# Three experts' rows stay on chip in a hybrid-attention and mixture-of-experts layer

## The chip, the cores and the metric

The kernel runs on one core of one Trainium2 chip. The metric is the device time of one execution in microseconds, as the median of a few runs. One execution was profiled as well; the profile gives the span from its first to its last instruction, with every instruction and transfer in it. Engines are called PE (TensorE), DVE (VectorE), ACT (ScalarE), POOL (GpSimd) and SP (the sync engine, which here only issues transfers).

## The reference, cut to what matters

One layer over 512 tokens (and 16 meta tokens) of width 1024, all in float32. The first half is attention in two head groups with one output projection; the change leaves its arithmetic alone. The second half is a mixture of 32 experts:

```python
u = rmsnorm(h, g_ffn).reshape(B * L, D)
group_logits = (u @ w_group + b_group).astype(jnp.float32)
...
top_v, top_i = lax.top_k(within, TOP_K)               # 2 of the 8 experts of the best of 4 groups
w_sel = jax.nn.softmax(top_v, axis=-1) * p_sel
combine = jnp.sum(jax.nn.one_hot(e_idx, N_EXPERTS, dtype=jnp.float32) * w_sel[..., None], axis=1)
for e in range(N_EXPERTS):
    hid = jax.nn.silu(u @ w1[e]) * (u @ w3[e])        # 1024 -> 256
    y = y + combine[:, e:e + 1] * (hid @ w2[e])       # 256 -> 1024
return h + y.reshape(B, L, D)
```

So each token gets the rows of exactly two experts, each times its own weight, added to its residual row.

## The kernel before, in words

Each engine has its own instruction list, written out by hand, and semaphores order them. The kernel runs projections, a first attention (8 heads), an up-projection, a second attention, the output projection with the router, and then the experts.

**Around the experts.** Tokens lie in four tiles of 128. The router makes, for each token, two expert numbers and two weights (`coef`, DVE, `weigh`), and a rank of the token in each expert. An expert has 64 slots. From the ranks PE builds index tables; POOL then gathers an expert's token rows from DRAM (`h_rows`) into one of two buffers (L840). The first gather waits for the store of the last row tile (L823).

**One expert on PE.** `turn_gathered` (L2085, through `turn_rows`, L2062) transposes the gathered rows, with a stride of eight columns; `expand` (L2094) multiplies them with w1 and w3; `turn_hidden` (L2108) transposes the hidden rows; `contract` (L2119) multiplies with w2, one expert later. ACT copies, applies silu and copies the result rows to `yh` (`store_rows`, L1206); DVE scales the transposed rows (`dve_turned`, L1643) and multiplies the gate (`dve_gate`, L1653). The loop is L2136. While the first gather is under way, PE runs filler matmuls (`keep_warm`, L2134).

**Weights.** An expert has 3 MB: w1, w3, w2 of 1 MB each. SP issues their loads in one queue, into a ring of seven slots. Slots come free as areas of the earlier stages do, so the first seven experts are loaded in pieces (L622 to L636), the last 1 MB of them, w2 of expert 6, when the routing tables that lie in its place have been read (`tables_read`). From expert 7 on, the loads of w1 and w3 wait until PE has finished the products of the expert seven places before (`h13_done`, L641), those of w2 until its contraction (`y_done`, L648). SP handles these in order: what it waits for holds back everything that is behind it.

**The end.** POOL scatters an expert's rows to DRAM (`y_rows`, L827), four gathers late (LAG); the row of token and choice goes to a place of its own, so that the two rows of a token lie side by side. When all 32 have been scattered (L673), SP loads four tiles of row pairs (`yg`, 1 MB each, L675). DVE adds the two rows, each times its weight, to the residual (L1691 to L1699: eight additions of 1024 columns), and SP stores each tile when it is made (L678). If an expert has more than 64 tokens, a slow path behind a branch runs after the loop; in the profile it isn't taken.

**Two places further ahead.** POOL masks the attention's probabilities and sums squares (`mask_probs`, L756); between its two passes it makes bfloat16 copies for the second attention (`narrow_mla`, L749), which PE waits for at L2018 before it goes on at L1926. ACT splits the output weights (`split_high`, L1092), whose second half lies in the ring's second slot.

Of the kernel before, what the change touches and what calls it, by code (L numbers as in the profile page):

```python
# [19 lines left out]
F32 = mybir.dt.float32  # L20
# [8 lines left out]
P = 128  # L29
# [39 lines left out]
ROUTE = NG + NE  # L69

# [77 lines left out]
def build(nc, a, out, slots=SLOTS):  # L148
# [20 lines left out]
    with ExitStack() as ctx:  # L169
# [71 lines left out]
        yg = [place(f"yg{t}", [P, 2, D], F32, r_qk + 8192 * t) for t in range(NT)]  # L241
# [6 lines left out]
        r_moe = r_u + 512  # L248
        assert r_qk + 2 * SLOT <= r_moe
# [132 lines left out]
        fb_scale = place("fb_scale", [slots, 1], F32, r_tri + 384)  # L382
        fb_pair = new("fb_pair", [slots, 1], I32)
# [23 lines left out]
        x_in = [sem(f"x_in{t}") for t in range(NT + 1)]  # L407
# [53 lines left out]
        yg_in = [sem(f"yg_in{t}") for t in range(NT)]  # L461
        first_added, out_made, out_stored = sem("first_added"), sem("out_made"), sem("out_stored")
# [7 lines left out]
        w2_v = a["w2"][0].rearrange("e (m p) n -> e p m n", p=P)  # L470
# [110 lines left out]
        def _(sp):  # L581

            sp.dma_start(xm[:, :], a["meta_tokens"]).then_inc(x_in[MT], 16)
            sp.dma_start(x[:, 0, :], x_tiles[0]).then_inc(x_in[0], 16)
            for t in range(1, NT):
                sp.dma_start(x[:, t, :], x_tiles[t]).then_inc(x_in[t], 16)
# [46 lines left out]
            load_expert(5, 5)  # L633
            sp.dma_start(w13[6][:, 1, :, :], w3_v[6]).then_inc(w13_in[6], 16)
            sp.wait_ge(tables_read, 1)
            sp.dma_start(w2s[6][:, :, :], w2_v[6]).then_inc(w2_in[6], 16)  # L636
# [14 lines left out]
            for e in range(RING, NE):  # L651
                load_w13(e)
                if e > RING:
                    load_w2(e - 1)
            load_w2(NE - 1)
# [16 lines left out]
            for b in range(2):  # L672
                sp.wait_ge(y_stored[b], 16 * NE // 2)  # L673
            for t in range(NT):
                sp.dma_start(yg[t][:, :, :], y_tiles[t]).then_inc(yg_in[t], 16)  # L675
# [6 lines left out]
        def _(pool):  # L682
# [123 lines left out]
            mask_probs(0)  # L806
            for n, u in enumerate(up_units[:-1]):
                narrow_mla(n, u)
# [11 lines left out]
            pool.wait_ge(idx_made, 1)  # L820

# [27 lines left out]
            for e in range(NE - LAG, NE):  # L849
                scatter_rows(e)  # L850

# [47 lines left out]
        def _(act):  # L899
# [23 lines left out]
            for j, t in enumerate(TOKEN_TILES):  # L923
                r = rows(t)
                src = xm[:, :] if t == MT else x[:, t, :]
                act.wait_ge(x_in[t], 16)
# [165 lines left out]
            def split_high(c):  # L1092

                act.wait_ge(wo_in[c // HALF_K], 16)
                act.activation(wo_hi[c // HALF_K][:, c % HALF_K, :], wo_chunk(c), ACT.Copy, scale=g_mix[:, c:c + 1]
# [110 lines left out]
            def store_rows(e):  # L1206
                b = e % 2
                act.wait_ge(y_done, e + 1)
                if e >= 2:

                    act.wait_ge(y_stored[b], 16 * (e // 2))
                act.activation(yh[b][:, :], ps[:, 6 + b, :], ACT.Copy).then_inc(y_copied, 1)  # L1212

            for e in range(NE):
                copy_hidden(e)
                silu(e)
                if e >= 1:
                    store_rows(e - 1)
            store_rows(NE - 1)
# [3 lines left out]
            with act.If(tripped > 0):  # L1223
                for b in range(2):
                    act.wait_ge(y_stored[b], 16 * NE // 2)
# [11 lines left out]
        def _(dve):  # L1237
# [403 lines left out]
            dve.sem_inc(tables_read, 1)  # L1641
# [18 lines left out]

            dve_turned(0)
            for e in range(NE):
                if e < NE - 1:
                    dve_turned(e + 1)
                dve_gate(e)

# [527 lines left out]
```

## Time and profile before

| | us |
|---|---|
| median of 3 runs (lowest to highest) | 648.66 (647.96 to 650.04) |
| the profiled execution | 650.51 |
| its span, first to last instruction | 648.9 |
| PE busy in it | 583.6 (90%) |
| DVE busy | 238.5 (37%) |
| ACT busy | 226.8 (35%) |
| POOL busy | 137.7 (21%) |

The mean granted TensorE clock was 0.959 of full speed. Of the chain that ended last, PE has 80%, transfers 7% and DVE 6%; "issue" is time in which an engine waited for nothing that the profile shows, 4% of it. Matmuls are pipelined, so PE's busy share is not a share of its peak. Float32 matmuls stand in the profile as two instructions each.

### The profile page before, as it was taken

To read this page: it belongs to the slowest core of one execution; us is meant where nothing else is said; L and a number is where in the kernel's file an instruction comes from. 1 tells how busy PE (TensorE), PEld (TensorE's weight loads), DVE (VectorE), ACT (ScalarE), POOL (GpSimd) and SP (SyncE) were. 2 spreads that over 40 slices of the span, in tenths; PEclk is the share of its full clock that TensorE was granted. 3 is DMA by queue.
4 is the path that set the end of the run, shared out by engine and by line. 5 is a ranking of instruction groups with operands and counts; after the bars stand their busy time and mean duration, and the time that the engine had idled before them with its cause. 6 is when DMAs were issued, how large, how long until landed. Compare 5 with 4: busy or idle time off the path is not lost.

```text
span 648.9 us, 9042 instructions
## 1 busy us (share of the span) xinstructions
PE 583.6 (90%) x3499; PEld 399.1 (62%) x3499; DVE 238.5 (37%) x552; ACT 226.8 (35%) x431; POOL 137.7 (21%) x224
## 2 busy tenths in 40 slices
PE   8799999998999997999999959999999997768840
PEld 7688778895666563666888626555565555445520
DVE  3644335234554864385736711111111110011106
ACT  6725415252645443774515602112212121111110
POOL 8100001110232211234300011332223331222110
PEclk9799799998999997999999989999999999999995
DMA  8910000007000004000878597999999999999939
GB/s 254 388 63 1 0 2 0 1 2 277 1 1 1 0 5 135 1 2 0 321 286 365 205 349 272 367 392 384 394 377 385 382 388 391 389 389 398 371 108 348
DMA packets 35820, 136.16 MB, mean 210 GB/s; under 512 B 8808, under 2 KB 10904, under 8 KB 26816
## 3 DMA queue, kind: packets, MB, share of 16 engines
q1 hardware_dynamic: 29536, 124.92, 50.7%
q0 software_dynamic: 5664, 8.55, 4.3%
q10 hardware_dynamic: 576, 2.10, 0.8%
q8 instruction: 29, 0.48, 0.3%
q14 instruction: 15, 0.12, 0.1%
HBM read 131.28 MB, written 12.65 MB: 222 GB/s over the span
## 4 chain that ended last, share of the span: by engine, by line
PE 80%; DMA 7%; DVE 6%; issue 4%; ACT 2%; SPq 1%; POOL 0%; ACTq 0%; POOLq 0%; DVEq 0%
PE ps L2104 18%; PE ps L1775 16%; PE ps L2129 9%; PE ps L1961 5%; PE ps L1851 5%; PE ps L2066 5%; PE ps L1906 5%; PE ps L1950 5%; DMA w_in_ffcq<-in_w_in 2%; DMA yg<-y_rows 2%; PE ps L2116 2%; DMA h_rows<-x 2%; PE ps L1926 1%; DMA xg<-h_rows,idx 1%; PE ps L1711 1%
## 5 line engine op out<-in xcount | busy, mean ns | idle before, releaser
L2104 PE MATMUL ps<-w,xt 128*64 128x256 f32 x1024 | 120.0, 388 | 18.3 <-issue 17.1
L2104 PEld LDWEIGHTS ps<-w,xt 128*64 128x64 f32 x1024 | 78.0, 140 | 69.3 <-issue 39.8
L1649 DVE TENSOR_TENSOR xt<-ps,g_ffn_c 128x512 f32<-128x512 f32 x32 | 22.1, 692 | 206.8 <-PE ps L2066 206.8
L2129 PE MATMUL ps<-w,hT 128*64 128x512 f32 x256 | 61.8, 604 | 0.0
L1195 ACT ACTIVATE hsb<-ps,row_scale 128x256 f32<-128x256 f32 x32 | 15.2, 474 | 130.8 <-PE ps L2104 130.8
L840 POOL DMA_INDIRECT xg<-h_rows,idx x32 | 30.4, 949 | 116.5 <-PE ps L2066 109.5
L830 POOL DMA_INDIRECT y_rows<-yh,idy x32 | 32.7, 1022 | 77.7 <-ACT yh L1212 77.7
L770 POOL TENSOR_SCALAR_AFFINE_SELECT probT<-probT 128x128 f32<-128x128 f32 (+2 forms) x80 | 23.5, 312 | 92.2 <-ACT probT L1115 91.5
L1961 PE MATMUL ps<-probT,vals 128*128 128x512 f32 (+4 forms) x160 | 42.6, 410 | 0.0
L1950 PE MATMUL ps<-qT,kT 68*128 68x400 f32 (+9 forms) x160 | 42.1, 407 | 0.0
L2066 PEld LDWEIGHTS ps<-ident,xg 64*128 64x128 f32 x256 | 30.6, 199 | 17.5 <-issue 17.5
L2066 PE MATMUL ps<-ident,xg 64*128 64x64 f32 x256 | 35.0, 278 | 5.1 <-DMA xg<-h_rows,idx 5.1
L1576 DVE TENSOR_REDUCE nmax<-ps 128x1 f32<-128x528 f32 (+1 forms) x64 | 27.9, 498 | 27.2 <-PE ps L1927 27.2
L1212 ACT ACTIVATE yh<-ps 128x512 f32<-128x512 f32 x32 | 19.1, 597 | 50.7 <-PE ps L2129 50.7
L1950 PEld LDWEIGHTS ps<-qT,kT 68*128 68x128 f32 (+1 forms) x160 | 26.8, 190 | 14.5 <-issue 7.7
L1961 PEld LDWEIGHTS ps<-probT,vals 128*128 128x128 f32 x160 | 26.8, 190 | 13.9 <-issue 7.1
L1565 DVE RECIPROCAL sums_s<-sums_s 128x512 f32<-128x512 f32 x8 | 26.8, 3351 | 21.8 <-ACT mixT L1125 21.8
L2129 PEld LDWEIGHTS ps<-w,hT 128*64 128x64 f32 x256 | 15.6, 136 | 24.1 <-issue 24.1
L1115 ACT ACTIVATE probT<-ps 128x416 f32<-128x416 f32 (+1 forms) x48 | 25.1, 540 | 4.6 <-PE ps L1950 4.4
L747 POOL CAST kTb<-kT 68x1024 bf16<-68x1024 f32 (+1 forms) x5 | 4.4, 887 | 97.4 <-PE ps L1775 85.2
L1124 ACT ACTIVATE sums_s<-ps 64x512 f32<-64x512 f32 x16 | 9.5, 592 | 37.7 <-PE ps L1961 37.6
L1711 PE MATMUL ps<-onesb,identb 128*128 128x512 bf16 x83 | 21.8, 404 | 0.8 <-DVE over L1639 0.8
(309 smaller groups left out, 940.7 us busy)
## 6 DMA issues: line engine op xcount, KB each, us to landing
w<-in_w SPq DMA_DIRECT2D x96, 1024.0 KB, 26.1
yg<-y_rows SPq DMA_DIRECT2D x4, 1024.0 KB, 7.8
x<-in_x SPq DMA_DIRECT2D x4, 512.0 KB, 5.5
w_in_v<-in_w_in SPq DMA_DIRECT2D x1, 2048.0 KB, 12.3
w_in_k<-in_w_in SPq DMA_DIRECT2D x1, 2048.0 KB, 17.3
w_in_q<-in_w_in SPq DMA_DIRECT2D x1, 2048.0 KB, 22.0
w_oa<-in_w_o SPq DMA_DIRECT2D x1, 2048.0 KB, 8.8
w_ob<-in_w_o SPq DMA_DIRECT2D x1, 2048.0 KB, 8.3
```

Source lines behind the costliest of these rows:

```text
L830: pool.indirect_dma_start(out=y_halves, out_offset=bass.IndirectOffsetOnAxis(ap=idy[:, e:e + 1].bitcast(U32), axis=0), in_=yh[e % 2][:, :] ...
L840: pool.indirect_dma_start(out=xg[e % 2][:, :, :].rearrange("p k n -> p (k n)"), out_offset=None, in_=h_rows, in_offset=bass.IndirectOffset ...
L1576: dve.tensor_reduce(nmax[g % 2][:, i:i + 1], max_scores(i), X, ALU.max, negate=True).then_inc(maxed, 1)
L1711: pe.matmul(ps[:, bank, :], identb[:, :], onesb[:, :].unsqueeze(1).to_broadcast([P, 4, P]), start=True, stop=True)
L1775: ins = pe.matmul(ps[0:unit_rows(u), n % 4, 0:w], ua[:, k, unit_cols(u)], wa[b][:, k, 0:w], start=(k == 0 and p == 0), stop=(k == DK - 1 a ...
L1851: ins = pe.matmul(ps[:, bank + q, :], m[:, k, i * P:(i + 1) * P], w[:, k, q * 512:(q + 1) * 512], start=(n == 0 and k == 0), stop=(n == 2 ...
L1906: ins = pe.matmul(ps[:, b0 + j, 0:nn], src[:, k, block_cols(t) if kind == "kv" else cols(t)], w[:, k, j * nn:(j + 1) * nn], start=(k == 0) ...
L1950: ins = pe.matmul(ps[:, b, c0:c0 + wide], kT[0:depth(g), h, block_cols(j)], qT[0:depth(g), h, q0:], start=True, stop=True)
L1961: ins = pe.matmul(ps[:, OUT, q0:SEQ], value(j, g % H), probT[g % 2][:, b, c0:c0 + SEQ - q0], start=(j == 0), stop=(j == 3))
L2066: ins = pe.transpose(ps[:, b, k * slots:(k + 1) * slots], src[:, k::DK], ident[half, half])
L2104: ins = pe.matmul(ps[j * slots:(j + 1) * slots, 2 + b, 0:F], xt[b][:, k, :], w13[s][:, j, k, :], start=(k == 0), stop=(k == DK - 1))
L2129: ins = pe.matmul(ps[q * slots:(q + 1) * slots, 6 + b, :], hT[b][:, m, :], w2s[s][:, m, q * 512:(q + 1) * 512], start=(m == 0), stop=(m == ...
```

## The change: what it does

The rows of the last three experts (29, 30, 31) are no longer scattered and loaded again.

- DVE makes the weights of these experts (`kept_coef`) and, for each token, its slot in them (`rank_code`). After expert 0's products PE turns the weights into slot order (`slot_coefs`); only when DVE has copied them out is `tables_read` signalled. So w2 of expert 6 is now loaded behind w1 and w3 of expert 7.
- One-hots of token by slot are built by DVE (`keep_hot`), turned by PE (`turn_kept`) and copied by ACT (`keep_comb`) in experts 28 to 30.
- The kept rows, times their weights, are split into a high part (ACT) and a remainder (DVE, `split_rows`). After the last contraction PE multiplies the one-hots with both parts (`combine`), into PSUM banks 0 to 7, four tiles of two banks each; a matmul covers 64 rows of contraction, one half of the array.
- The pair loads wait for the scatters of the 29 other experts. Places without a row must now read as zero: POOL clears `y_rows` with a 4 MB store after the first masking pass, and ACT's first `split_high` waits for it, as the zeros lie in its place.
- Of the eight additions DVE does five; three (tile 2's second row, both of tile 3) PE does with diagonal matrices of the weights that POOL makes (`combine_loaded`, float32). DVE then adds each tile's PSUM sum (`add_kept`).
- The last 1 MB before expert 7's loads (w3 of expert 6) waits until the first two gathers have landed.
- w2 is laid out with two neighbouring rows in a partition, so that each partition's part is 8 KB in one piece instead of two of 4 KB; PE's transposes then take every other hidden column.
- The filler matmuls before the first expert go from 18 to 16.

The diff, cut; names of semaphores that only change are left out (`x_in` becomes `tile_in`, which now counts both the input tile and the row pairs).

```diff
+KEPT = 3
+SENT = NE - KEPT
+BY_PE = [(NT - 2, 1), (NT - 1, 0), (NT - 1, 1)]
...
-yg = [place(f"yg{t}", [P, 2, D], F32, r_qk + 8192 * t) for t in range(NT)]
...
+yg = [place(f"yg{t}", [P, 2, D], F32, ring + 8192 * t if t < NT - 1 else r_moe) for t in range(NT)]
...
+kept_coef = late_new("kept_coef", [P, NT, 2, KEPT])
+kept_rank = late_new("kept_rank", [P, NT, 2, KEPT])
+rank_one = late_new("rank_one", [P, NT, 2])
+kept_at = ring + 3 * SLOT
+kept_hot = [place(f"kept_hot{b}", [P, NT, 2 * slots], F32, kept_at + 2048 * b) for b in range(KEPT)]
+comb = [place(f"comb{b}", [P, SEQ], F32R, kept_at + 6144 + 2048 * b) for b in range(KEPT)]
+y_hi = [place(f"y_hi{b}", [P, D // 2], F32R, kept_at + 12288 + 2048 * b) for b in range(KEPT)]
+y_lo = [place(f"y_lo{b}", [P, D // 2], F32R, kept_at + 18432 + 2048 * b) for b in range(KEPT)]
+zeros = place("zeros", [P, D], F32, ring + SLOT)
+coef_diag = [place(f"coef_diag{n}", [P, P], F32, r_moe + 8192 + 512 * n) for n in range(len(BY_PE))]
...
-w2_v = a["w2"][0].rearrange("e (m p) n -> e p m n", p=P)
+w2_v = a["w2"][0].rearrange("e (p m) n -> e p m n", m=FK)
...
     load_expert(5, 5)
+    for b in range(2):
+        sp.wait_ge(xg_in[b], 16)
     sp.dma_start(w13[6][:, 1, :, :], w3_v[6]).then_inc(w13_in[6], 16)
-    sp.wait_ge(tables_read, 1)
-    sp.dma_start(w2s[6][:, :, :], w2_v[6]).then_inc(w2_in[6], 16)
...
         load_w13(e)
         if e > RING:
             load_w2(e - 1)
+        else:
+            sp.wait_ge(tables_read, 1)
+            sp.dma_start(w2s[6][:, :, :], w2_v[6]).then_inc(w2_in[6], 16)
     load_w2(NE - 1)
...
-        sp.wait_ge(y_stored[b], 16 * NE // 2)
+        sp.wait_ge(y_stored[b], 16 * ((SENT + 1 - b) // 2))
     for t in range(NT):
-        sp.dma_start(yg[t][:, :, :], y_tiles[t]).then_inc(yg_in[t], 16)
+        sp.dma_start(yg[t][:, :, :], y_tiles[t]).then_inc(tile_in[t], 16)
...
     mask_probs(0)
+    step(pool.memset(zeros[:, :], 0.0))
+    pool.dma_start(y_rows.rearrange("(p r) d -> p r d", p=P),
+                   zeros[:, :].unsqueeze(1).to_broadcast([P, 2 * SEQ // P, D])).then_inc(y_zeroed, 16)
     for n, u in enumerate(up_units[:-1]):
         narrow_mla(n, u)
...
-    for e in range(NE - LAG, NE):
+    for e in range(NE - LAG, SENT):
         scatter_rows(e)
+    for n, (t, k) in enumerate(BY_PE):
+        pool.wait_ge(h13_done, SENT - 1)
+        pool.tensor_scalar(coef_diag[n][:, :], ident[:, :], coef[:, t, k:k + 1], None, ALU.mult
+                           ).then_inc(diag_made, 1)
...
+        if e >= SENT:
+            k = e - SENT
+            act.activation(y_hi[k][:, :], ps[:, 6 + b, :], ACT.Copy, scale=slot_coef[:, k:k + 1]
+                           ).then_inc(y_copied, 1)
+            return
         if e >= 2:
...
+    def keep_comb(k):
+        act.wait_ge(kept_turned, k + 1)
+        act.activation(comb[k][:, :], ps[:, (SENT - 1 + k) % 2, :], ACT.Copy).then_inc(comb_made, 1)
     for e in range(NE):
         copy_hidden(e)
         silu(e)
         if e >= 1:
             store_rows(e - 1)
+        if SENT - 1 <= e < NE - 1:
+            keep_comb(e - SENT + 1)
...
     weigh(LAST)
-    dve.sem_inc(tables_read, 1)
+    dve.tensor_tensor(kept_coef[:, :, :, :], ehots[:, :, :, SENT:],
+                      coef[:, :, :].unsqueeze(3).to_broadcast([P, NT, 2, KEPT]), ALU.mult
+                      ).then_inc(coefs_made, 1)
+    step(dve.tensor_scalar(rank_one[:, :, :], ranks_all[:, :, :], 1.0, None, ALU.add))
+    step(dve.tensor_tensor(kept_rank[:, :, :, :], ehots[:, :, :, SENT:],
+                           rank_one[:, :, :].unsqueeze(3).to_broadcast([P, NT, 2, KEPT]), ALU.mult))
+    step(dve.tensor_tensor(rank_code[:, :, :], kept_rank[:, :, 0, :], kept_rank[:, :, 1, :], ALU.add))
+    step(dve.tensor_scalar(rank_code[:, :, :], rank_code[:, :, :], -1.0, None, ALU.add))
...
+    def keep_hot(k):
+        if k == 0:
+            dve.wait_ge(y_done, SENT - 3)
+        for t in range(NT):
+            ins = dve.tensor_scalar(kept_hot[k][:, t, :].rearrange("p (q s) -> p q s", q=2),
+                                    iota_f[:, :].unsqueeze(1).to_broadcast([P, 2, slots]),
+                                    rank_code[:, t, k:k + 1], None, ALU.is_equal)
+        ins.then_inc(kept_made, 1)
+    def split_rows(k):
+        e = SENT + k
+        dve.wait_ge(y_copied, e + 1)
+        dve.scalar_tensor_tensor(out=y_lo[k][:, :], in0=ps[:, 6 + e % 2, :], scalar=slot_coef[:, k:k + 1],
+                                 in1=y_hi[k][:, :].bitcast(F32), op0=ALU.mult, op1=ALU.subtract
+                                 ).then_inc(y_split, 1)
     dve_turned(0)
     for e in range(NE):
         if e < NE - 1:
             dve_turned(e + 1)
         dve_gate(e)
+        if e == 0:
+            dve.wait_ge(coefs_turned, 1)
+            dve.tensor_copy(slot_coef[:, :], ps[:, COUNT, NE:NE + KEPT]).then_inc(tables_read, 1)
+        if SENT - 2 <= e < NE - 2:
+            keep_hot(e - SENT + 2)
+        if e == SENT + 1:
+            split_rows(0)
...
+    def add_rows(t, parts=2):
+        dve.wait_ge(tile_in[t], 32)
+        for k in range(parts):
+            step(dve.scalar_tensor_tensor(out=x[:, t, :], in0=yg[t][:, k, :], scalar=coef[:, t, k:k + 1],
+                                          in1=x[:, t, :], op0=ALU.mult, op1=ALU.add))
+    def add_kept(t):
+        dve.wait_ge(combined, t + 1)
+        dve.tensor_tensor(x[:, t, :], x[:, t, :], pair(2 * t, D), ALU.add).then_inc(out_made, 1)
+    add_rows(0)
+    split_rows(1)
+    split_rows(2)
+    add_rows(1)
+    add_rows(2, 1)
     for t in range(NT):
-        dve.wait_ge(yg_in[t], 16)
-        for k in range(2):
-            if k == 1:
-                dve.wait_ge(first_added, t + 1)
-            ins = dve.scalar_tensor_tensor(out=x[:, t, :], in0=yg[t][:, k, :],
-                                           scalar=coef[:, t, k:k + 1], in1=x[:, t, :], op0=ALU.mult,
-                                           op1=ALU.add)
-            ins.then_inc(out_made if k == 1 else first_added, 1)
+        add_kept(t)
...
-                    ins = pe.matmul(dst, w[:, j, k, m * P:(m + 1) * P], src[:, k, :], start=(k == 0),
+                    ins = pe.matmul(dst, w[:, j, k, m::FK], src[:, k, :], start=(k == 0),
...
+        if e > SENT:
+            pe.wait_ge(comb_made, e - SENT)
...
+        if e == 1:
+            pe.wait_ge(tables_read, 1)
         for m in range(FK):
-            ins = pe.transpose(turned_hidden(b)[:, m, :], hsb[b][:, m * P:(m + 1) * P], ident[:, :])
+            ins = pe.transpose(turned_hidden(b)[:, m, :], hsb[b][:, m::FK], ident[:, :])
...
+        if e - 2 >= SENT:
+            pe.wait_ge(y_split, e - 1 - SENT)
...
+    def slot_coefs():
+        pe.wait_ge(coefs_made, 1)
+        for t in range(NT):
+            for k in range(2):
+                ins = pe.matmul(ps[:, COUNT, NE:NE + KEPT], slot_hot[:, t, k, :], kept_coef[:, t, k, :],
+                                start=(t == 0 and k == 0), stop=(t == NT - 1 and k == 1))
+        ins.then_inc(coefs_turned, 1)
+    def turn_kept(k):
+        pe.wait_ge(kept_made, k + 1)
+        for t in range(NT):
+            ins = pe.transpose(ps[:, (SENT - 1 + k) % 2, t * P:(t + 1) * P], kept_hot[k][:, t, :], ident[:, :])
+        ins.then_inc(kept_turned, 1)
     pe.wait_ge(over_made, 1)
-    keep_warm(7, 18)
+    keep_warm(7, 16)
...
+            slot_coefs()
+        if SENT - 1 <= e < NE - 1:
+            turn_kept(e - SENT + 1)
...
+    def combine_loaded(n):
+        t, k = BY_PE[n]
+        pe.wait_ge(diag_made, n + 1)
+        pe.wait_ge(tile_in[t], 32)
+        for q in range(2):
+            ins = pe.matmul(ps[:, 2 * t + q, :], coef_diag[n][:, :], yg[t][:, k, q * 512:(q + 1) * 512],
+                            start=False, stop=(n != 1))
+        return ins
+    def combine(t, k):
+        for q in range(2):
+            rows_q = slice(q * slots, (q + 1) * slots)
+            for n, part in enumerate((y_hi[k], y_lo[k])):
+                ins = pe.matmul(ps[:, 2 * t + q, :], comb[k][rows_q, t * P:(t + 1) * P], part[rows_q, :],
+                                start=(k == 0 and n == 0),
+                                stop=(k == KEPT - 1 and n == 1 and t < NT - 2))
+        return ins
+    pe.wait_ge(comb_made, KEPT)
+    pe.wait_ge(y_split, KEPT - 1)
+    for k in range(KEPT - 1):
+        for t in range(NT - 1):
+            combine(t, k)
+    pe.wait_ge(y_split, KEPT)
+    for t in range(NT - 2):
+        combine(t, KEPT - 1).then_inc(combined, 1)
+    combine(NT - 2, KEPT - 1)
+    for k in range(KEPT):
+        combine(NT - 1, k)
+    combine_loaded(0).then_inc(combined, 1)
+    combine_loaded(1)
+    combine_loaded(2).then_inc(combined, 1)
```

## Rows read from the trace of the kernel before

**Rows 1.** Chain of waits, the end: start us, duration us, what it was.

```profile
626.45 3.14 DMA y_rows<-yh,idy
...
631.01 12.21 DMA yg<-y_rows
...
644.57 1.28 DVE x L1696
```

**Rows 2.** Timeline, the end, POOL and PE: start us, duration us, engine, line, what.

```profile
608.42 1.01 POOL L830 DMA_INDIRECT y_rows<-yh,idy  x1 [7.57 <-ACT yh L1212]
...
621.37 3.65 PE L2129 MATMUL ps<-w,hT 128*64 128x512 f32 x16
```

**Rows 3.** Windows of the expert stage: stretch, length, busy of each engine, PEclk, DMA, GB/s.

```profile
550.00:600.00 50.00, 39.57 (x270) 23.62 (x268) 5.80 (x12) 8.10 (x18) 10.98 (x12) 0.97 1.02 393
620.00:622.00 2.00, 1.44 (x11) 0.55 (x8) 0.21 (x1) 0.75 (x2) 0.00 (x0) 1.00 0.10 39
634.00:637.00 3.00, 0.00 (x0) 0.00 (x0) 2.54 (x3) 0.00 (x0) 0.00 (x0) 0.50 1.02 431
```

**Rows 4.** Chain of waits in the late expert stage.

```profile
535.74 1.89 issue
537.62 3.67 PE ps L2104 x32
...
579.78 2.83 issue
582.61 5.17 PE ps L2104 x32
```

**Rows 5.** Chain of waits at the stage's start.

```profile
376.90 8.15 DMA xg<-h_rows,idx
...
387.08 5.64 PE ps L2104 x32
```

**Rows 6.** Timeline at the stage's start, PE and the sync queue.

```profile
376.02 4.06 PE L1711 MATMUL ps<-onesb,identb 128*128 128x512 bf16 x18 [0.84 <-DVE over L1639]
...
392.77 0.33 SPq L642 DMA_DIRECT2D w<-in_w  x1
```

**Rows 7.** Windows around the first gathers, columns as in rows 3.

```profile
366.00:377.00 11.00, 8.25 (x65) 5.90 (x64) 8.75 (x53) 4.29 (x9) 1.06 (x2) 1.00 1.00 395
377.00:382.00 5.00, 3.08 (x15) 1.18 (x12) 0.00 (x0) 0.00 (x0) 1.90 (x2) 1.00 1.03 411
382.00:389.00 7.00, 3.03 (x18) 2.12 (x20) 0.69 (x1) 0.00 (x0) 0.94 (x1) 0.66 0.91 264
```

**Rows 8.** Windows in the loads of experts 0 and 1.

```profile
321.50:323.00 1.50, 1.50 (x10) 1.31 (x11) 1.50 (x3) 1.48 (x3) 0.00 (x0) 1.00 1.01 426
324.00:325.50 1.50, 1.50 (x9) 1.22 (x8) 1.50 (x3) 0.00 (x0) 0.00 (x0) 1.00 0.98 396
```

**Rows 9.** Chain of waits, four pieces of known shapes.

```profile
28.25 1.85 PE ps L1789 x16
...
98.26 5.57 PE ps L1775 x24
...
215.41 3.43 PE ps L1906 x8
...
364.25 1.29 DVE x L1420
```

**Rows 10.** Instructions by line: line, what, count, shortest/median/longest ns, first and last start.

```profile
L1649 DVE TENSOR_TENSOR xt<-ps,g_ffn_c x32: 690/692/693, 386.3 to 613.5; 128x512 f32<-128x512 f32 x32
...
L740 POOL DMA_DIRECT2D table<-zero_i x1: 603/603/603, 18.1 to 18.1; - x1
...
L754 POOL CAST kTb<-kT x5: 291/1042/1044, 222.2 to 239.0; 97x1024 bf16<-97x1024 f32 x4, 97x128 bf16<-97x128 f32 x1
```

**Rows 11.** Timeline between the attentions, POOL and PE.

```profile
219.76 1.27 POOL L789 TENSOR_TENSOR sq_sum<-sq_sum,sq_one 128x512 f32<-128x512 f32 x1 [0.18 <-POOL sq_one L787]
...
251.85 0.58 PE L1926 MATMUL ps<-kTb,qTb 97*128 97x512 bf16 x1 [2.56 <-ACT mix_root L1019]
```

More of the change, by code:

```diff
@@ L382, in build @@
         fb_scale = place("fb_scale", [slots, 1], F32, r_tri + 384)
+        rank_code = place("rank_code", [P, NT, KEPT], F32, r_tri + 416)
+        slot_coef = place("slot_coef", [P, KEPT], F32, r_tri + 480)
+        kept_coef = late_new("kept_coef", [P, NT, 2, KEPT])
[8 more added lines that the diff above has]
+        coef_diag = [place(f"coef_diag{n}", [P, P], F32, r_moe + 8192 + 512 * n) for n in range(len(BY_PE))]
         fb_pair = new("fb_pair", [slots, 1], I32)
@@ L406, in build @@
         eps_made, dve_gf = sem("eps_made"), sem("dve_gf")
-        x_in = [sem(f"x_in{t}") for t in range(NT + 1)]
+        tile_in = [sem(f"tile_in{t}") for t in range(NT + 1)]
         win_in = {b: sem(f"win_in_{b}") for b in BLOCK_ORDER}
@@ L460, in build @@
         idy_made = sem("idy_made")
-        yg_in = [sem(f"yg_in{t}") for t in range(NT)]
-        first_added, out_made, out_stored = sem("first_added"), sem("out_made"), sem("out_stored")
+        y_zeroed, coefs_made, coefs_turned, kept_made, kept_turned, comb_made, y_split, combined = (
+            sem(n) for n in ("y_zeroed", "coefs_made", "coefs_turned", "kept_made", "kept_turned", "comb_made",
+                             "y_split", "combined"))
+        diag_made = sem("diag_made")
+        out_made, out_stored = sem("out_made"), sem("out_stored")
         x_tiles = a["x"][0].rearrange("(t p) d -> t p d", p=P)
@@ L581, in _ @@
         def _(sp):
-            sp.dma_start(xm[:, :], a["meta_tokens"]).then_inc(x_in[MT], 16)
-            sp.dma_start(x[:, 0, :], x_tiles[0]).then_inc(x_in[0], 16)
+            sp.dma_start(xm[:, :], a["meta_tokens"]).then_inc(tile_in[MT], 16)
+            sp.dma_start(x[:, 0, :], x_tiles[0]).then_inc(tile_in[0], 16)
             for t in range(1, NT):
-                sp.dma_start(x[:, t, :], x_tiles[t]).then_inc(x_in[t], 16)
+                sp.dma_start(x[:, t, :], x_tiles[t]).then_inc(tile_in[t], 16)
             for b in BLOCK_ORDER:
@@ L820, in _ @@
             pool.wait_ge(idx_made, 1)
+            pool.wait_ge(y_zeroed, 16)
             for b in range(2):
@@ L925, in _ @@
                 src = xm[:, :] if t == MT else x[:, t, :]
-                act.wait_ge(x_in[t], 16)
+                act.wait_ge(tile_in[t], 16)
                 step(act.activation(scrap[0:r, :], src, ACT.Square, accum_out=ss[0][0:r, j:j + 1]))
@@ L1094, in split_high @@
                 act.wait_ge(wo_in[c // HALF_K], 16)
+                if c == 0:
+                    act.wait_ge(y_zeroed, 16)
                 act.activation(wo_hi[c // HALF_K][:, c % HALF_K, :], wo_chunk(c), ACT.Copy, scale=g_mix[:, c:c + 1]
@@ L1224, in _ @@
                 for b in range(2):
-                    act.wait_ge(y_stored[b], 16 * NE // 2)
+                    act.wait_ge(y_stored[b], 16 * ((SENT + 1 - b) // 2))
                 with act.Fori(0, NE) as e:
@@ L2142, in _ @@
                     contract(e - 1)
+                if e == 0:
+                    slot_coefs()
+                if SENT - 1 <= e < NE - 1:
+                    turn_kept(e - SENT + 1)
             contract(NE - 1)
@@ L2159, in _ @@
                         second_product(4, sil[0], w2s[0]).then_inc(fb_pe_step, 1)
+                        pe.wait_ge(fb_act_step, n * 2)
+                        pe.sem_inc(waits_ended, 1)
+            def combine_loaded(n):
[28 more added lines that the diff above has]
+            combine_loaded(2).then_inc(combined, 1)
 _INS = ['x', 'meta_tokens', 'g_attn', 'w_in', 'b_f', 'g_fox_q', 'g_fox_k', 'g_q_lat', 'w_uq', 'g_kv_lat', 'w_ukv',
```

## The prediction

> **What bounds the kernel now.** I read the chain of waits from its end, then the same stretch by engine, then the rates of the expert stage, and the stage's start last. The end first [rows 1, 2]: TensorE (PE) leaves the last expert at 625.02 (621.37 + 3.65). After it stand one scatter of 3.14 us, a load of the four row-pair tiles that lands at 643.22 (631.01 + 12.21), a last addition that ends at 645.85 (644.57 + 1.28), and 3.05 us of output store to the span's end at 648.90: 23.9 us in which PE does nothing. In the rates [rows 3] the reader is to see, from 550 to 600, the DMA share at 1.02 while PE is busy for 39.6 of 50 us: there the weight stream is the bound and not PE. The chain shows where that begins [rows 4]: from 535.74 on a wait of some 1.9 us stands before an expert's products; before that there is none. So an expert's start late in the stage is when its weights land, and that goes back to when the stream could start on expert 7: the first products of expert 0 had to end (392.72) before the queue issued that load at 392.77 [rows 5, 6]. Two things can move the end: the start of that stream, and the tail after it.
>
> **The start of the experts.** The first gather is issued at 376.90 and lands after 8.15 us [rows 5], with the DMA share at 1.00 to 1.03 [rows 7]. The change keeps the last 1 MB of weights (1.05 MB) out of the queue until both gathers have landed, and puts one 1 MB w2 load behind expert 7. With 5 MB of weights and 0.52 MB of row store queued (5.76 MB), and 395 GB/s moving 4.35 MB up to 377, 1.4 MB are left at the issue: 3.4 us at 411 GB/s [rows 7]. For the gather's own rows I add 1.2 us, half of what an unhindered scatter takes after its descriptor work (3.14 less about 1 of POOL) [rows 1]. The gather then takes 4.6, bounded by 3.14 and 8.15: 3.5 us gained, bounds 0 and 5.0. The filler matmuls go from 18 to 16: 16/18 of 4.06 ends at 379.63 [rows 6], so PE's gap before the transposes falls from 5.1 us to 1.9. The granted clock was 0.66 of full in 382 to 389 (partly at 1.2 GHz) [rows 7], and the first products took 5.64 instead of 3.67 [rows 4, 5]. A wait of 1.89 was followed by products at 3.67, one of 2.83 by 5.17 [rows 4]. So I take 3.67: 2.0 more. Together expert 0's products end 5.5 us earlier (bounds 0 to 7).
>
> The arithmetic that VectorE gains here (five small instructions behind the routing weights, all over by about 378) runs while the gather is under way; its cover would be gone only if the gather took under 2 us. The eight little matmuls of slot_coefs come behind expert 0's products; at most they cost what eight 512-column ones do, 6.9 us (twice 3.43 [rows 9]), at least nothing. I take 2. They only delay expert 1, whose release the queue doesn't need while it still moves 3.1 MB (8 us at 393 GB/s).
>
> **The stream.** From the release on the stream carries 1 MB more (w2 of expert 6): 1.05 MB at 393 GB/s is 2.7 us later [rows 3]. Against that, all w2 loads now have one 8 KB row a partition instead of two of 4 KB. In the first loads a stretch of w1/w3 (8 KB) ran at 426 GB/s, one of w2 at 396 [rows 8]. For 25 MB (26.2 MB) that is 66.2 against 61.5 us: between 0 and 4.7 saved. I take 2, as windows of 1.5 us straddle the edges of a transfer. The strided weight reads of PE that go with it I cost at nothing, since turn_rows reads with a larger stride now; its cover is the wait of 1.9 us before each late expert. The stream's end moves by -5.5 + 2.7 - 2.0 = -4.8 us, with bounds of +2.7 and -9.0.
>
> The three groups of kept one-hots: four transposes of 128 columns are as many columns as one f32 matmul of 512, so 0.86 us (3.43 for four [rows 9]) in each of experts 28 to 30, beside a wait of 1.9 that swallows them. ACT's three extra copies and VectorE's twelve one-hots run on engines that are idle most of this stage. POOL's three diagonals follow its last scatter and have until PE's last products.
>
> **The tail.** Scatter, load and additions no longer wait for experts 29 to 31. The scatter of expert 28 was issued at 608.42 [rows 2]; 4.8 earlier, and at the loaded gather's 8.15 us, its rows are there at 611.8. The last weights land by about 622, where the DMA share has sunk to 0.10 [rows 3], so by 617.2 now. The sync queue's pair loads stand right behind them: 1.05 MB at 431 GB/s [rows 3] is 2.4 us each, and the tiles land at 619.6, 622.1, 624.5 and 626.9. VectorE adds tile 0 (2 x 1.28 [rows 1]) until 622.2 and then splits expert 30's rows (0.69, the 128x512 PSUM product [rows 10]) until 622.9. There PE can start: its last contraction ended at 620.2. This gap of 2.7 is like the 2.83 that cost 1.5 [rows 4]; I put 1 for it. Then 48 one-pass (float32r) matmuls of 512 columns over 64 rows: at 0.232 each one after another (5.57 for 24 [rows 9]) 11.1 us; if the upper and the lower 64 rows of the array work side by side, 5.6. The trace has no pairs of row halves. The nearest are column parts: 16 instructions on 32-column parts took 1.85, while eight on the whole array took 3.43 [rows 9]. Four-fold sharing is plain there, so I take two-fold, 5.6, and keep 11.1 as the other end. Six whole-array f32 matmuls for the diagonals: 6 x 0.86 = 5.2. PE ends at 622.9 + 1.0 + 5.6 + 5.2 = 634.7; VectorE, with tiles 1 and 2 added by 627.5, is waiting for it. One addition out of PSUM (1.29 [rows 9]) and the store (3.05) end it at 639.0.
>
> The Trainium skill (page "TensorE: Matmul & The Clock Gate", "Part 3: Packing small matmuls") says that matmuls in different row groups run at once, and reports 3.07 times for four; by it the 5.6 stands, and no run here shows it. The same skill ("DMA: Bandwidth & Descriptors", "Queues, rings and completion order") has each DMA engine take turns between queues packet by packet. By it a gather would lose only some packets' time to a weight load, and holding 1 MB back would bring little; the 8.15 against 3.14 speaks against it, and the second rival is this case.
>
> **Sum.** 648.9 - 639.0 = 9.9 us off the span, of which 4.8 are the stream and 5.1 the tail. The profiled execution took 650.51 with 1.6 outside the span, so 640.6 in its terms; it lay 1.85 above the median of 648.66, and for that the forecast is 638.8.
>
> The zeroed row buffer: POOL clears a tile and issues a 4 MB store after its last squares, at 221.0 (219.76 + 1.27) [rows 11]. PE needs POOL's last copy for the second attention, which starts at 251.85 [rows 11]: 30.9 us, of which eight copies take 8.3 (1.04 each [rows 10]) and the clearing, put at the 1.27 of the instruction before it, little. The 21 us left hide the issue, whose price is unknown: the nearest row is POOL's 64 KB store, 0.60 us [rows 10]. If it goes by instruction it is 0.6, by bytes (64 times) 38.6. I take a few us, since that row is itself mostly one instruction: nothing on the path.
>
> **Rivals.**
> 1. PE's row halves don't share the array: +5.6, so 644.4. For it: no such pair in the trace, and two matmuls of one half follow each other in the order written. Against: column parts share.
> 2. The gather lands no sooner (its 8.15 is not the weights' doing): no start gain, and the extra 1 MB stays: +5.5, so 644.3. For it: a second wait, the row store of the last tile, lies right before and is not shortened. Against: 3.14 when the queue is empty. With rival 1 as well it is 649.9, within the noise of before.
> 3. The slower side: POOL is held by the 4 MB store beyond the 21 us it has. The place is narrow_mla, the engine waiting PE at 251.85; from 21 us on each us costs one. At 38.6 it is +17.6, so 656.4. Against: by rows (128 there, 1,024 here) it would be 4.8 us, well inside the 21.
> 4. The early pair loads don't come early: the sync queue waits for a late scatter. Then the tail's 5.1 is lost, 643.9; the scatter has 5.4 us to spare, so I give it little.
>
> **How the numbers follow.** Forecast with its own range (633.6, with the best ends of gather, w2 and clock, to 641): 0.48. Rival 1: 0.22. Rival 2: 0.14. Rivals 1 and 2 together: 0.05. Rival 3: 0.07. Rival 4: 0.04. The measurement tells about 0.3% (1.9 us) from no change. Faster: 0.48 + 0.22 + 0.14 + 0.04 = 0.88; same 0.05; slower 0.07. The range from 633.5 to 646 leaves out the joint case, rival 3 and some of the lower edge: under 2 in 10.
>
> **What would show it.** Right: a gather of about 4.6 us, expert 0's products at 3.67 and ending near 387; expert 31's products starting near 612; the pair loads issued before the last contraction; PE busy to about 635. Wrong: a gather still at 8 (start), products of expert 31 at 617 or later (stream), the 48 matmuls taking 11 us (tail), or PE waiting at 252 for POOL. If the pair loads land after 627, the whole tail sum is wrong.

## The result and the profile after

The median fell from 649.14 to 645.82 us (13 executions each, side by side): ratio 0.9945, 95% interval 0.9927 to 0.9964, so 3.3 us faster and 7.0 above the forecast. The profiled execution took 646.90, its span is 645.0. The page of the changed kernel, its first lines:

```profile
span 645.0 us, 9246 instructions
...
PE 601.3 (93%) x3585; PEld 414.2 (64%) x3585; DVE 246.7 (38%) x574; ACT 228.6 (35%) x434; POOL 138.2 (21%) x226
```

The end of its chain of waits, which answers to [rows 1] (start us, duration us, what):

```profile
608.84 6.90 DMA y_rows<-yh,idy
615.74 0.02 issue
615.76 8.67 DMA yg<-y_rows
624.43 0.02 issue
624.45 1.29 DVE x L1768
625.75 0.03 issue
625.77 1.30 DVE x L1768
627.07 0.02 issue
627.09 0.76 DVE y_lo L1724
627.85 0.14 issue
627.99 7.38 PE ps L2287 x48
635.37 5.36 PE ps L2278 x12
640.74 0.02 issue
640.76 1.22 DVE x L1773
```

The pair loads are issued at 615.76, while the last weights still come. PE's last contraction ends at 625.39. From there to the span's end it is 19.63 us, against 23.86 before: the tail gives 4.2.

The stage's start, as in [rows 5]:

```profile
377.86 7.29 DMA xg<-h_rows,idx
385.28 1.08 PE ps L2148 x8
386.45 0.70 DVE xt L1698
387.20 5.31 PE ps L2189 x32
```

The gather takes 7.29 (8.15 before), and expert 0's products end at 392.50 (392.72 before). Expert 31's products start at 617.06, against 616.77: the prediction's sign against its stream (617 or later) is there.

Executions differ in when they come to the experts, so I count the stream from the issue of the first expert weight (310.4 before, 311.8 after): expert 31 starts 306.3 us behind it before and 305.3 after. The account of the span closes: 1.3 later at the first weight (0.4 of it is there at 252 already, below), 1.0 gained in the stream, 4.2 in the tail, together 3.9 (648.9 to 645.0).

### The profile page after: what moved, and what is told of

Same layout as the page of the kernel before. It is cut to its first block, busy times and chain, and to the rows that moved or that the text cites. A ratio compares the mean times of both kernels' runs of the same rounds, so it can differ in the third digit from the quotient of the medians.

```text
span 645.0 us, 9246 instructions
## 1 busy us (share of the span) xinstructions
PE 601.3 (93%) x3585; PEld 414.2 (64%) x3585; DVE 246.7 (38%) x574; ACT 228.6 (35%) x434; POOL 138.2 (21%) x226
## 4 chain that ended last, share of the span: by engine, by line
PE 79%; DVE 9%; DMA 6%; issue 3%; ACT 2%; SPq 0%; ACTq 0%; POOLq 0%; DVEq 0%
PE ps L2189 17%; PE ps L1857 15%; PE ps L2218 8%; PE ps L2043 5%; PE ps L1933 5%; PE ps L1988 5%; PE ps L2148 5%; PE ps L2032 5%; DMA w_in_ffcq<-in_w_in 2%; PE ps L2203 2%; PE ps L2008 2%; DMA yg<-y_rows 1%; PE ps L1793 1%; PE ps L1830 1%; PE ps L2287 1%
## 5 line engine op out<-in xcount | busy, mean ns | idle before, releaser
L2189 PE MATMUL ps<-w,xt 128*64 128x256 f32 x1024 | 118.2, 384 | 15.0 <-issue 14.1
L2189 PEld LDWEIGHTS ps<-w,xt 128*64 128x64 f32 x1024 | 77.5, 138 | 62.3 <-issue 33.5
L855 POOL DMA_INDIRECT y_rows<-yh,idy x29 | 29.4, 1015 | 64.2 <-ACT yh L1248 64.2
L2148 PEld LDWEIGHTS ps<-ident,xg 64*128 64x128 f32 x256 | 30.6, 200 | 15.2 <-issue 15.2
L2032 PEld LDWEIGHTS ps<-qT,kT 68*128 68x128 f32 (+1 forms) x160 | 27.2, 193 | 14.8 <-issue 8.0
L1248 ACT ACTIVATE yh<-ps 128x512 f32<-128x512 f32 x29 | 17.3, 597 | 46.4 <-PE ps L2218 46.4
L2218 PEld LDWEIGHTS ps<-w,hT 128*64 128x64 f32 x256 | 15.6, 136 | 22.6 <-issue 18.8
L1793 PE MATMUL ps<-onesb,identb 128*128 128x512 bf16 x81 | 23.1, 428 | 0.8 <-DVE over L1681 0.8
## 6 DMA issues: line engine op xcount, KB each, us to landing
y_rows<-zeros POOLq DMA_DIRECT2D x1, 4096.0 KB, 12.3
```

The costliest lines, as they stand in the source:

```text
L855: pool.indirect_dma_start(out=y_halves, out_offset=bass.IndirectOffsetOnAxis(ap=idy[:, e:e + 1].bitcast(U32), axis=0), in_=yh[e % 2][:, :] ...
L1793: pe.matmul(ps[:, bank, :], identb[:, :], onesb[:, :].unsqueeze(1).to_broadcast([P, 4, P]), start=True, stop=True)
L2032: ins = pe.matmul(ps[:, b, c0:c0 + wide], kT[0:depth(g), h, block_cols(j)], qT[0:depth(g), h, q0:], start=True, stop=True)
L2148: ins = pe.transpose(ps[:, b, k * slots:(k + 1) * slots], src[:, k::DK], ident[half, half])
L2189: ins = pe.matmul(ps[j * slots:(j + 1) * slots, 2 + b, 0:F], xt[b][:, k, :], w13[s][:, j, k, :], start=(k == 0), stop=(k == DK - 1))
L2218: ins = pe.matmul(ps[q * slots:(q + 1) * slots, 6 + b, :], hT[b][:, m, :], w2s[s][:, m, q * 512:(q + 1) * 512], start=(m == 0), stop=(m == ...
```

## The experiments

All were timed in five rounds, each group beside the kernel before on one chip; between groups the ratios are to be compared. "Queue empty" is one minus the DMA share (of all transfers), wherever that share is below one, added up over half-microsecond windows from 364 to 400. "Empty in all" is the same from the first expert weight's issue to expert 31's start. The last four columns are from one profiled execution of each, the last two counted from the first expert weight's issue.

| kernel | median, us | ratio to before [95%] | queue empty | empty in all | expert 0's products end | expert 31's start |
|---|---|---|---|---|---|---|
| before | 649.1 to 650.6 | 1 | 8.0 | 27.2 | 82.3 | 306.3 |
| changed | 645.82 | 0.9945 [0.9927, 0.9964] | 10.8 | 30.6 | 80.7 | 305.3 |
| e1_hold_more | 646.61 | 0.9954 [0.9937, 0.9971] | 11.4 | 33.5 | 76.1 | 307.2 |
| e2_no_hold | 645.36 | 0.9932 [0.9908, 0.9956] | 12.2 | 34.5 | 83.0 | 307.8 |
| e3_split_first | 642.71 | 0.9898 [0.9870, 0.9926] | 9.5 | 32.6 | 81.4 | 306.5 |
| e4_w2_4k | 648.52 | 0.9968 [0.9944, 0.9991] | 11.2 | 32.7 | 81.5 | 309.9 |
| e5_coefs_early | 643.32 | 0.9891 [0.9864, 0.9918] | 7.9 | 29.6 | 81.5 | 304.5 |
| e6_early_free | 644.92 | 0.9931 [0.9910, 0.9951] | 7.1 | 30.5 | 82.4 | 304.4 |
| e7_both | 642.11 | 0.9881 [0.9858, 0.9904] | 6.9 | 29.8 | 82.1 | 304.2 |
| e8_both_hold | 638.91 | 0.9831 [0.9810, 0.9852] | 7.3 | 30.0 | 81.5 | 303.3 |
| e9_hold_five | 645.03 | 0.9917 [0.9893, 0.9941] | 11.9 | 33.3 | 77.9 | 307.0 |
| e10_hold_three | 639.27 | 0.9818 [0.9797, 0.9840] | 8.0 | 29.7 | 77.9 | 303.9 |

The question was where the start's 5.5 us went. Theory P is the prediction's: the late experts follow expert 0's end. Theory Q: they follow the total time in which the queue stands empty.

**e1_hold_more**: the three weights of expert 5 are held back for the gathers as well, 4 MB in all instead of 1.

```diff
-            load_expert(5, 5)
             for b in range(2):
                 sp.wait_ge(xg_in[b], 16)
+            load_expert(5, 5)
```

> The changed kernel, but the 3 MB of expert 5 too are held back until the first two gathers have landed. Theory Q (the first gather waits for weights that are already queued, on the transfer engine that is furthest behind; and the stream's end goes by bytes plus the time in which the queue stands empty): the first gather takes 4.6 us or less instead of 7.29, expert 0's products end by 388 instead of 392.5, yet the queue is empty for some 9 us before the gather has landed, where the changed kernel had some 6 to 7 in all, so expert 31's products start 2 to 4 us after 617.1 and the time is 648 to 650. Theory P (of the prediction: what counts is when expert 0's products end): products of expert 31 start 4 to 5 us before 617, time near 641. Rival L (the first gather takes 7 us whatever is queued): gather still 7 or more, products end at 392, 3 MB come later for nothing, time 649 to 651.

Its chain at the stage's start:

```profile
376.80 4.96 PE ps L1793 x16
381.75 1.04 PE ps L2148 x8
382.88 0.70 DVE xt L1698
383.63 3.67 PE ps L2189 x32
```

The chain no longer goes through the gather, which was issued at 377.28: the transposes start 4.5 us later, when the filler matmuls end. The products take 3.67 and end 4.6 us earlier than in the changed kernel, counted from the first weight. That is the start that was forecast. Yet expert 31 starts 1.9 later, and the time is the same within the intervals. P falls here. Q's sign is right and its 648 to 650 too high: the tail took 18.0 us instead of 19.6 (see "The tail" below).

**e2_no_hold**: the two waits for the gathers are left out.

```diff
-            for b in range(2):
-                sp.wait_ge(xg_in[b], 16)
```

> The changed kernel without its wait for the gathers: w3 of expert 6 is queued right behind expert 5, as before; w2 of expert 6 stays behind expert 7. Theory Q: the first gather takes 7.5 to 8.5 us, expert 0's products end within 1 us of 392.5, the queue's empty time only changes its place; expert 31's products start within 1 us of 617.1 and the time is 645 to 647. If the wait was worth what was forecast, its loss shows: expert 31's products 3 to 5 us later, time 649 to 651.

The gather takes 8.19, as before the change, and the time is that of the changed kernel (0.9932 against 0.9945, intervals overlapping). As the change places it, the hold gains nothing in the medians. In the profiled executions expert 31 starts later without it (307.8, against 305.3 in the changed kernel and 306.5 in e3, which has the same stream), and the tail, 18.0 us as in e1, hides that. Q had put expert 31 within 1 us of 617.1 (it started at 618.64).

**e3_split_first**: DVE splits the rows of experts 30 and 31 before it adds the first loaded rows.

```diff
-            add_rows(0)
             split_rows(1)
             split_rows(2)
+            add_rows(0)
```

> The changed kernel with the order of three steps on DVE turned round: the rows of experts 30 and 31 are split before tile 0's loaded pair is added. Theory T (PE starts its 48 combining matmuls late because the splits stand behind an addition that waits for the first pair load): PE starts them near 625.5 instead of 628.0, without the half-clock stretch after a gap of 2.6 us; PE ends near 636.5 instead of 640.7, DVE's last addition then follows its own queue, time 3 to 4 us below the changed kernel's 645.8, so 642. Rival: the last pair load (landing near 632) is the bound behind it: PE's last diagonals start only then, and the gain is under 1.5 us.

The end of its chain, and the combining matmuls by line (line, engine, operation, operands, count, busy us, mean ns, idle before):

```profile
624.00 0.70 ACT y_hi L1242
624.70 0.03 issue
624.72 0.75 DVE y_lo L1724
625.47 1.20 DVE x L1768
...
630.66 1.30 DVE x L1768
631.96 0.02 issue
631.98 3.48 DVE x L1773 x3
```

```profile
L2287 PE MATMUL ps<-y_hi,comb 64*128 64x512 f32 x24 | 5.3, 395 | 0.0
L2287 PE MATMUL ps<-y_lo,comb 64*128 64x512 f32 x24 | 5.2, 387 | 0.0
```

PE goes on at 623.90, where its contraction ended at 623.95, and the 48 matmuls take 5.75 us (to 629.65) at the full clock. Now DVE's additions stand in the chain in PE's place. From the contraction's end it is 16.2 us to the span's end instead of 19.6 (18.0 in e1 and e2), and the time falls by 3.1, with intervals that just do not touch.

**e4_w2_4k**: w2 comes as two 4 KB pieces a partition again, and the transposes and products go by their old order.

```diff
-w2_v = a["w2"][0].rearrange("e (p m) n -> e p m n", m=FK)
+w2_v = a["w2"][0].rearrange("e (m p) n -> e p m n", p=P)
```

> The changed kernel with w2 in two pieces of 4 KB a partition again (and PE's transposes of hidden columns without stride). If 8 KB pieces speed the stream as the prediction took it, expert 31's products start about 2 us later than 617.1 (bounds 0 and 4.7), and the time is 647.8. If the piece's size does nothing: within 0.5 us of 645.8.

It is slower than the changed kernel by 1.5 us by the ratios (whose intervals overlap) and by 2.7 by the medians. Expert 31 starts at 309.9, behind all others, 3.3 and 4.6 behind e3 and the changed kernel.

**e5_coefs_early** and **e6_early_free**: `slot_coefs` stands ahead of the first transposes, so that w2 of expert 6 (1 MB) is queued behind w3 of expert 6 and not behind expert 7; e6 leaves the hold out as well.

```diff
             sp.dma_start(w13[6][:, 1, :, :], w3_v[6]).then_inc(w13_in[6], 16)
+            sp.wait_ge(tables_read, 1)
+            sp.dma_start(w2s[6][:, :, :], w2_v[6]).then_inc(w2_in[6], 16)
...
-                else:
-                    sp.wait_ge(tables_read, 1)
-                    sp.dma_start(w2s[6][:, :, :], w2_v[6]).then_inc(w2_in[6], 16)
...
             turn_gathered(0)
...
-                if e == 0:
-                    slot_coefs()
```

> The slot coefficients are read before the first gathered tile is turned, so that the second kernel weight w2 of expert 6 (1 MB) can again be queued right behind w3 of expert 6 instead of behind expert 7's loads; the hold stays. Theory Q (the late experts start when the weights' queue has delivered everything; what counts is how long the queue stands empty, and where the gather lands is nothing): 1 MB goes into the time that the queue now stands empty, expert 31's products start about 2.5 us earlier than in the changed kernel, the time is 643 to 643.5, whatever the gather does. Rival S (the 1 MB only moves, since the whole set of bytes is delivered at the same end): expert 31's products start within 0.5 us of the changed kernel's, the time is 645.5 to 646.5. Both: expert 0's products start no more than 0.5 us later, for the one copy in front of them.

> As the kernel before it in this list, but nothing is held back for the gathers. Theory Q: the queue stands empty least of all of these; the gather takes 8 us or more as in the kernel before, expert 0's products are at the lower clock and end 1 to 2 us later, expert 31's products start no later than with the hold, and the time is 642.5 to 643.5. Rival P (expert 0's end carries through to the end): 644.5 to 645.5, later than with the hold by what expert 0 ends later.

With the hold, the 1 MB put back is worth 3.5 us (0.9945 to 0.9891, intervals apart), and the queue stands empty for 7.9 us as before the change. Rival S falls. Without the hold the same move gains nothing by the ratios (0.9932 to 0.9931), which Q did not expect: 644.92 lies in P's range for e6, not in Q's.

**e7_both** and **e8_both_hold**: e6 and e5, each with e3's order on DVE.

> As the last one (coefficients early, nothing held), and the second and third tiles are split for TensorE before the first addition of loaded rows. If stream and tail add up: 645.8 - 2.5 - 3.1 = 640.2 (639.5 to 641), ratio to before 0.986. If an earlier end of the products only lets the tail wait longer for its loaded rows: 642 to 643, with TensorE waiting for the second or third tile's split.

> Coefficients early, the hold kept, and the two tiles split first. Theory Q: within 1 us of the kernel without the hold, 639.5 to 641. Rival P: 1 to 2 us faster than that one.

The gains of stream and tail add up in e8: 638.91, 1.7% below the kernel before and ahead of both kernels. Here, too, the hold is worth something, 3.2 us (0.9881 against 0.9831, intervals apart). Q had e8 within 1 us of e7 and P had it 1 to 2 us ahead: P has the sign, neither the size. In e7 the hoped 640.2 was missed by 1.9.

**e9_hold_five** and **e10_hold_three**: e8 with 5 MB and 3 MB held back in place of 2, to set P against Q once more where the hold does help. The edit of e10:

```diff
-            load_expert(5, 5)
+            sp.dma_start(w13[5][:, 0, :, :], w1_v[5]).then_inc(w13_in[5], 16)
+            sp.dma_start(w13[5][:, 1, :, :], w3_v[5]).then_inc(w13_in[5], 16)
             for b in range(2):
                 sp.wait_ge(xg_in[b], 16)
+            sp.dma_start(w2s[5][:, :, :], w2_v[5]).then_inc(w2_in[5], 16)
```

> Coefficients early, two tiles split first, and 5 MB instead of 2 MB held back for the first gathers (the three weights of expert 5 too). Both theories: the gather takes about 4.4 us, expert 0's products 3.67, ending near 386, 5 us earlier than with 2 MB held. Theory P (the experts follow expert 0's end): about 634, 5 us faster than with 2 MB. Theory Q (only the time that the queue stands empty counts): the queue stands empty about 2 us longer than with 2 MB, expert 31's products start 1 to 2 us later after the first weight load, 640 to 641.

> The same with 3 MB held back (w2 of expert 5 and the last two weights of expert 6). The gather takes 5 to 6 us. Theory P: 636 to 637.5. Theory Q: within 1 us of the kernel with 2 MB held, 638 to 640, since what the queue leaves empty under the gather it saves in front of expert 7.

Windows of e8 and then of e9 around the gather (stretch, length, busy of PE, PEld, DVE, ACT, POOL, granted clock, DMA share, GB/s):

```profile
374.00:378.00 4.00, 3.15 (x20) 1.49 (x18) 2.13 (x14) 0.00 (x0) 2.02 (x2) 1.00 1.01 426
378.00:382.00 4.00, 2.36 (x20) 2.04 (x17) 0.16 (x1) 0.00 (x0) 0.00 (x0) 1.00 0.68 217
382.00:386.00 4.00, 2.67 (x16) 1.96 (x18) 0.69 (x1) 0.00 (x0) 0.94 (x1) 0.68 0.58 180
386.00:390.00 4.00, 4.00 (x20) 2.13 (x19) 0.00 (x0) 0.00 (x0) 0.00 (x0) 0.50 0.98 382
390.00:394.00 4.00, 3.65 (x30) 2.51 (x28) 0.98 (x2) 2.03 (x3) 0.94 (x1) 0.97 0.50 157
```

```profile
374.00:378.00 4.00, 1.68 (x14) 1.10 (x15) 2.98 (x18) 0.00 (x0) 0.18 (x1) 0.88 0.06 25
378.00:382.00 4.00, 4.00 (x14) 1.59 (x13) 0.80 (x6) 0.00 (x0) 1.84 (x2) 0.70 0.36 106
382.00:386.00 4.00, 3.22 (x29) 2.94 (x26) 0.85 (x2) 0.00 (x0) 0.04 (x1) 1.00 0.50 163
386.00:390.00 4.00, 4.00 (x36) 2.61 (x37) 0.00 (x0) 0.31 (x1) 0.90 (x1) 1.00 1.02 428
390.00:394.00 4.00, 3.65 (x32) 2.60 (x33) 0.98 (x2) 1.72 (x3) 0.93 (x1) 1.00 1.02 346
```

In e9 PE has its full clock where e8's was halved (386 to 390: 1.00 against 0.50), and expert 0's products end 3.6 us earlier. But the queue moves 25 GB/s from 374 to 378, where e8 moves 426; in front of expert 7's loads (390 to 394) it wins back only part. Expert 31 starts 3.7 later, and the time is 5.6 longer by the ratios (6.1 by the medians). In e10 the products end as early as in e9, the queue stands empty for 0.7 more than in e8, and the time is e8's within the intervals. P expected 4.9 and 1.4 to 2.9 gained; Q had the sign of e9 and the value of e10. Its 2 us for e9 were too low (4.6 more empty up to 400, 5.6 slower), and expert 0's end near 386 was missed by both (389.64), since PE's fillers and `slot_coefs` keep the transposes until 384.16.

## Why the prediction was wrong

**The failed step: "So an expert's start late in the stage is when its weights land, and that goes back to when the stream could start on expert 7".** The first half holds. The second leaves out that the queue has a fixed amount to deliver between 364 and the end, so that a microsecond in which it stands empty for the gather costs as much as one in which it waits for expert 0. The sum booked expert 0's 5.5 us in full and nothing for the hold. e1, e9 and e10 brought expert 0's end 3.6 to 4.6 us forward, and expert 31 came 1.9 later, 3.7 later and 0.6 later. This kept the forecast wrong even where its start came true.

The column "empty in all" shows it over the whole stretch. Expert 31's start less this time is 273.3 to 274.9 us in all ten kernels with 8 KB pieces, whatever expert 0 did, and 279.1 and 277.1 in the two with 4 KB pieces (before and e4). So in these executions its start follows the empty time and the size of the pieces, and nothing else of more than 1.6 us. Some of that empty time lies ahead of 364, where no edit acts (13.3 to 16.0 us): this is why the changed kernel and e3, whose streams are the same, differ by 1.2 in the last column. From 364 on the queue is empty for 17.3 us in the changed kernel and for 13.2 before. The prediction had 2.8 less (5.5 gained, 2.7 lost); it became 4.1 more.

**The start as such: "The gather then takes 4.6".** It took 7.29, and the first products took 5.31 instead of 3.67, behind a gap of 2.85 us on PE. One-microsecond windows of the changed kernel, columns as above:

```profile
380.00:381.00 1.00, 1.00 (x6) 0.38 (x5) 0.00 (x0) 0.00 (x0) 0.19 (x1) 0.85 1.02 434
381.00:382.00 1.00, 1.00 (x6) 0.46 (x5) 0.00 (x0) 0.00 (x0) 0.00 (x0) 1.00 1.02 389
382.00:383.00 1.00, 0.43 (x2) 0.00 (x0) 0.00 (x0) 0.00 (x0) 0.00 (x0) 1.00 0.89 197
383.00:384.00 1.00, 0.00 (x0) 0.00 (x0) 0.00 (x0) 0.00 (x0) 0.00 (x0) 1.00 0.16 49
384.00:385.00 1.00, 0.00 (x0) 0.00 (x0) 0.00 (x0) 0.00 (x0) 0.00 (x0) 1.00 0.05 20
385.00:386.00 1.00, 0.72 (x7) 0.75 (x7) 0.00 (x0) 0.00 (x0) 0.00 (x0) 1.00 0.00 0
```

The engines are full for 4.1 us from the issue, where 3.4 were put, and then the last packets of the first two gathers trickle (the second was issued at 379.22): a share of 0.05 is 0.8 of one engine out of 16. The 1.2 us set for the gather's own rows became 3. Rival 2 happened, though not for its reason: in e1, with 4 MB held, the transposes start 4.5 us after the issue, so the weights in front do make the 8.15. The Trainium skill's rule weighed there ("DMA: Bandwidth & Descriptors", "Queues, rings and completion order", turns packet by packet) fits the little that 1 MB brings here (0.86 us), and not the 4.5 of e1.

**The 1 MB behind expert 7**, put at 2.7, cost 3.5 (e5 against the changed kernel) and 4.3 (e8 against e3), each with the hold, and by the ratios nothing without it (e6 against e2).

**The 8 KB pieces**, put at 2.0: 1.5 to 2.7 in e4. The nearest like for like, e5 and the kernel before, have the same order of loads and the same empty time up to 400, and differ by 1.8 in expert 31's start. With the empty time taken off, as above, the pieces are worth 2.4 (e4 against the changed kernel) to 4.4 (before against changed). So the 2.0 was right or somewhat low, and within its bounds of 0 and 4.7.

**`slot_coefs`**, put at 2: 1.85 us for 16 instructions at 393.80. Right, but its price lay elsewhere: behind expert 0's products it is what forced the 1 MB behind expert 7.

**The tail**, forecast at 18.8, took 19.6. Its terms beside what was measured: gap before PE 2.7 and 2.6; the 48 matmuls with the clock 6.6 and 7.38 (5.74 to 5.76 in e1 to e4, so 5.6 was right and the clock cost 1.6 in this execution); diagonals 5.2 and 5.36; last addition 1.29 and 1.22; store 3.05 and 3.0. Rival 1 is out: 48 in 5.75 is 0.120 us each, against 0.232 for one alone in [rows 9], so two row halves give 1.94 times. With it the Trainium skill's rule on row groups ("TensorE: Matmul & The Clock Gate", "Part 3: Packing small matmuls") is borne out here for two. Three of e3's combining pairs, from its timeline (start us, duration us, engine, line, what; the two of an x2 start within 0.04 us of each other):

```profile
624.45 0.41 PE L2287 MATMUL ps<-y_hi,comb 64*128 64x512 f32 x2
624.68 0.42 PE L2287 MATMUL ps<-y_lo,comb 64*128 64x512 f32 x2
624.90 0.42 PE L2287 MATMUL ps<-y_hi,comb 64*128 64x512 f32 x2
```

The clock under the combining matmuls of the changed kernel, as windows with the columns above (the third number from the end is the granted clock):

```profile
629.00:630.00 1.00, 1.00 (x10) 0.95 (x8) 0.96 (x2) 0.00 (x0) 0.00 (x0) 0.74 0.27 115
630.00:631.00 1.00, 1.00 (x8) 0.93 (x6) 1.00 (x1) 0.00 (x0) 0.00 (x0) 0.50 0.12 49
```

The same gap of 2.6 to 2.8 us stands in all six profiled executions with this order on DVE. In three of them (changed, e5, e6) the matmuls then took 7.35 to 7.38 us, in the other three (e1, e2, e4) 5.74 to 5.76. So a tail of 19.6 or 18.0 is luck of the execution, and 1 us for the gap was a fair middle. The last pair load lands at 631.82. The prediction had called a landing after 627 the end of its tail sum, yet it is 6.4 behind the last contraction, where the sum had 6.7: the stream is late, not the load. What the prediction passed over is that the 2.6 us gap was only an order on DVE; e3 took it away and gained 3.1.

**Rivals 3 and 4** are out. The pair loads came early (above). POOL's clearing and its 4 MB store take 0.95 and 0.89 us, and PE, at 252.25, has the same 2.56 of idle time before it as in [rows 11]. Timeline of the changed kernel, POOL, then PE:

```profile
221.37 0.95 POOL L828 MEMSET zeros<- 128x1024 f32 x1
222.62 0.89 POOL L829 DMA_DIRECT2D y_rows<-zeros  x1 [0.30 <-POOL zeros L828]
...
252.25 0.58 PE L2008 MATMUL ps<-kTb,qTb 97*128 97x512 bf16 x1 [2.56 <-ACT mix_root L1048]
```

By these sizes the forecast for the changed kernel would have been start 0, +3.5, -2 and -4.2: 2.7 gained, where 3.3 were measured. The measured 645.8 lies just inside the forecast's wide range (633.5 to 646), near the prices of rivals 1 and 2 (644.4 and 644.3). That is luck: rival 1 did not happen, and the stream's loss came from time in which the queue was empty.

**Open.** Why the hold of 2 MB is worth 3.2 us in e8 over e7 (and 1.6 to 2.6 in e5 over e6), and nothing in the changed kernel. The profiled executions of e6 and e7 are each the fastest of their kernel (642.84 and 639.49), and there expert 31 starts within 0.9 us of e5's and e8's; so no trace shows where their typical executions lose it. In the changed kernel the traces do show a gain (17.3 us empty from 364 on, and 16.6 in e3, against 20.2 in e2), which e2's shorter tail covers; whether typical executions do the same is open. Also open is why the clock falls behind the same gap in some executions only. Differences of under 1 us in the last column of the table were not leaned on.

## What to carry to other kernels

Where a weight queue bounds a stage, add up the time in which it stands empty before you book an earlier consumer: holding loads back for a latency buys that latency with queue time, and in these traces paid only as far as the queue would have stood empty anyway. A load that is moved behind a later wait can cost its bytes at the queue's rate and more (2.7 us by the rate, 3.5 and 4.3 measured); look for the small computation that forces it there, and move that instead. When a tail moves from one engine to another, check what the engine that feeds the new one does first: here one reordering was worth nearly as much as the whole change.

## What the runs showed of the hardware

- Two matmuls on the upper and lower 64 rows run side by side: 512 columns in one pass took 0.39 us each in e3, and a pair of them started every 0.23. The 48 took 5.75 us.
- A gather behind a full weight queue ended with stragglers: in the last two of its 7.29 us, with a second gather under way, 2.6 and then 0.8 of 16 transfer engines were busy (shares 0.16 and 0.05).
- A 4 MB store of one tile repeated, issued by POOL, held POOL for 0.89 us; it landed after 12.3.
- PE's clock in the changed kernel was 0.50 from 378 to 380, while only fillers ran, and again below full speed under the products (0.68 from 388 to 392), behind 2.85 us without work; in e1, e9 and e10, where the gap before the transposes was closed, the products ran at 3.67.
- The same gap of 2.6 to 2.8 us in the tail was followed by a halved clock (0.50 from 630 to 632 in the changed kernel) in three executions of six.
